# A decoder layer with 64 experts: expert results summed into the tokens by a matmul instead of through DRAM

### What does this kernel compute?

```python
def moe_ffn(h, w_router, router_bias, w_gate, w_up, w_down):
    ...
    wts = jnp.take_along_axis(scores, idx, axis=-1)
    wts = wts / jnp.sum(wts, axis=-1, keepdims=True)
    ...
    xs = t[row_tok].reshape(n_blocks, MOE_BLOCK, d)
    def expert_block(args):
        xb, e = args
        hid = jax.nn.silu(xb @ w_gate[e]) * (xb @ w_up[e])     # D_EXPERT = 256
        return hid @ w_down[e]
    ys = lax.map(expert_block, (xs, blk_e)).reshape(n_rows, d)
    out = jnp.zeros((n_tok, d), h.dtype).at[row_tok].add(ys * row_w[:, None].astype(h.dtype))
    return out.reshape(b, s, d)

# around it: x2 = x2 + gate2 * moe_ffn(h2); out = rms_norm(x2, final_norm_w)
```

### Which lines change?

`scatter`, the DRAM tensor `y_dram` and the read-back are gone. For each step VectorE builds `spread` (128 rows x 512 tokens: the pair's weight where the row belongs to the token, else 0). One step late, TensorE multiplies it with the step's results (4 tiles of tokens x 2 halves of 512 columns, eight matmuls into two PSUM banks in turn) between turning the next rows and turning the hidden rows, and VectorE adds each product to `x2` after it has made the hidden rows. The sum of the last step comes after the loop. `yb` is one buffer instead of two, gate/up uses one PSUM bank instead of two, and the list of a step's rows holds the weight beside the token; it is made in two sums instead of one.

```diff
@@ sync
-            for s in range(2):
-                sp.wait_ge(y_stored[s], 16 * ((n_valid + 1 - s) // 2))
-            for i in range(NT):
-                for s in range(2):
-                    if i >= 2:
-                        sp.wait_ge(x3_ready, i - 1)
-                    sp.dma_start(yg[2 * (i % 2) + s], y_dram[T * s + P * i:T * s + P * i + P, :]).then_inc(yg_loaded[i % 2], 16)
@@ gpsimd
+            pool.wait_ge(ranked, 1)
+            pool.iota(iota_tok, pattern=[[1, T]], base=0, channel_multiplier=0, allow_small_or_imprecise_dtypes=True).then_inc(tok_iota, 1)
...
-            def scatter(q, s, n):
-
-                pool.wait_ge(y_ready, 2 * q + 2)
-                pool.tensor_copy(step_dst[s][:], row_list[:, bass.ds(q + LIST_STEP, 1)]).then_inc(ids_ready, 1)
-                pool.wait_ge(ids_ready, n + 1)
-                pool.sem_inc(passed)
-                pool.indirect_dma_start(out=y_dram, out_offset=bass.IndirectOffsetOnAxis(ap=step_dst[s][:], axis=0),
-                                        in_=yb[s], in_offset=None, bounds_check=2 * T - 1, oob_is_err=False)\
-                    .then_inc(y_stored[s], 16)
@@ tensor
+            list_sum(bank[2], 0)
+            list_sum(proj_ps[1], 1)
...
+            def add_up(q):
+
+                pe.wait_ge(spread_ready, q + 1)
+                pe.wait_ge(y_ready, 2 * q + 2)
+                for o, (i, half) in enumerate(SUM_ORDER):
+                    if not (isinstance(q, int) and q == 0 and o < 2):
+                        pe.wait_ge(added, 8 * q + max(o - 1, 0))
+                    pe.matmul(SUM_BANK[o % 2][:], spread[:, P * i:P * i + P], yb[:, 512 * half:512 * half + 512], start=True, stop=True)\
+                      .then_inc(summed, 1)
+
             def step(q, s):
...
-                            mm = pe.matmul(GU_BANK[s % 2][BLK * c:BLK * c + BLK, :], xgT[s % 2][:, k, BLK * c:BLK * c + BLK],
+                            mm = pe.matmul(GU_BANK[BLK * c:BLK * c + BLK, :], xgT[s % 2][:, k, BLK * c:BLK * c + BLK],
...
                 turn_rows(q + 1, (s + 1) % AHEAD)
+                if not (isinstance(q, int) and q == 0):
+                    add_up(q - 1)
                 pe.wait_ge(hid_ready, q + 1)
...
+            add_up(pe.value_load(n_steps_u[0:1, 1:2], min_val=MIN_STEPS - 1, max_val=N_STEP - 1))
@@ vector
+            def add_rows(q, which):
+
+                for o in which:
+                    i, half = SUM_ORDER[o]
+                    part = x2[:, i, 512 * half:512 * half + 512]
+                    dve.wait_ge(summed, 8 * q + (o + 1))
+                    dve.tensor_tensor(part, part, SUM_BANK[o % 2][:], ALU.add).then_inc(added, 1)
+
+            def step_dve(q):
                 dve.wait_ge(gu_act, q + 1)
-                dve.tensor_tensor(e_hid, e_act, GU_BANK[s][:, F_EXP:2 * F_EXP], ALU.mult).then_inc(hid_ready, 1)
-                if not first:
-                    dve.wait_ge(y_stored[s], 8 * (q - s))
+                dve.tensor_tensor(e_hid, e_act, GU_BANK[:, F_EXP:2 * F_EXP], ALU.mult).then_inc(hid_ready, 1)
+                if not (isinstance(q, int) and q == 0):
+                    add_rows(q - 1, range(2 * NT))
+                dve.tensor_copy(row_now, row_vals[:, bass.ds(q, 1), :].rearrange("p b v -> p (b v)")).then_inc(now_ready, 1)
+                dve.wait_ge(now_ready, q + 1)
+                dve.tensor_scalar(spread, iota_tok, row_now[:, 0:1], row_now[:, 1:2], ALU.is_equal, ALU.mult).then_inc(spread_ready, 1)
                 for half in range(2):
                     c = slice(512 * half, 512 * half + 512)
                     dve.wait_ge(down_done, 2 * q + half + 1)
-                    dve.tensor_tensor(yb[s][:, c], bank[4 + half][:], bc_gate2[:, c], ALU.mult).then_inc(y_ready, 1)
+                    dve.tensor_tensor(yb[:, c], bank[4 + half][:], bc_gate2[:, c], ALU.mult).then_inc(y_ready, 1)
...
             for i in range(NT):
-                a, b = yg[2 * (i % 2)], yg[2 * (i % 2) + 1]
-                dve.wait_ge(yg_loaded[i % 2], 32 * (i // 2 + 1))
-                d(dve.scalar_tensor_tensor(x2[:, i, :], a, pair_s[:, i, 0:1], x2[:, i, :], ALU.mult, ALU.add))
-                d(dve.scalar_tensor_tensor(x2[:, i, :], b, pair_s[:, i, 1:2], x2[:, i, :], ALU.mult, ALU.add), x3_ready)
+                add_rows(n_last, range(2 * i, 2 * i + 2))
                 if i:
                     last_norm(i - 1)
             last_norm(NT - 1)
```

More of the change, by code:

```diff
@@ L95, in build @@
           w_router, router_bias, w_expert_gate, w_expert_up, w_expert_down, final_norm_w,
-          h2_dram, y_dram, stat_dram, weight_dram, mod_dram, out):
+          h2_dram, stat_dram, weight_dram, mod_dram, out):
     x_dram = x.rearrange("a (i p) d -> p (a i) d", p=P)
@@ L134, in build @@
         step_of_blk, col_of_blk = apart[0:N_EXP, 0:N_BLK].bitcast(F32), sb("col_of_blk", [N_EXP, N_BLK])
-        entry = sb("entry", [P, 2, 2, NT])
+        entry = sb("entry", [P, 2, NT])
         rows = sb("rows", [N_ROWS, P])
@@ L354, in build @@
         hidT = place("late", F_EXP).rearrange("p (j t) -> p j t", j=2)
-        yb = [place("late", D) for _ in range(2)]
+        yb = place("late", D)
         h2T = hT
@@ L367, in build @@
         hot = [gate_sb[:, 1, 256 * s:256 * s + 256].rearrange("p (i e) -> p i e", i=NT) for s in range(2)]
-        both_hot = place("late", NT * N_EXP).rearrange("p (i e) -> p i e", i=NT)
-        hot_sum = place("late", NT * N_EXP).rearrange("p (i e) -> p i e", i=NT)
+        iota_tok = place("late", T)
+        both_hot = iota_tok[:, 0:NT * N_EXP].rearrange("p (i e) -> p i e", i=NT)
+        hot_sum = iota_tok[:, NT * N_EXP:2 * NT * N_EXP].rearrange("p (i e) -> p i e", i=NT)
+        spread = gate_sb[:, 0, :]
         picked = place("late", NT * N_EXP).rearrange("p (i e) -> p i e", i=NT)
@@ L378, in build @@
         at_row = place("late", NT * N_EXP).rearrange("p (i e) -> p i e", i=NT)
-        pair_s = sm(8).rearrange("p (i s) -> p i s", i=NT)
+        pair_s = sm(8).rearrange("p (s i) -> p s i", s=2)
         pair_z = sm(4)
@@ L386, in build @@
         blk_new = place("late", N_BLK)[0:1].bitcast(U32)
-        n_steps_u = sb("n_steps_u", [1, 1], U32)
+        n_steps_u = sb("n_steps_u", [1, 2], U32)
         n_steps = sb("n_steps", [P, 4])
-        row_list = place("late", 2 * LIST_STEP).bitcast(U32)
+        row_list = place("late", LIST_STEP).bitcast(U32)
+        row_vals = place("late", 2 * LIST_STEP).rearrange("p (b v) -> p b v", v=2)
+        row_now = place("late", 2)
         in_row = xgT[1].rearrange("p k t -> p (k t)").rearrange("p (s i r) -> p s i r", s=2, i=NT)
         in_step = place("late", 2 * NT * LIST_STEP).rearrange("p (s i b) -> p s i b", s=2, i=NT)
-        list_term = place("late", 2 * NT * 2 * LIST_STEP).rearrange("p (s i v b) -> p s i v b", s=2, i=NT, v=2)
+        list_term = [place("late", 2 * NT * LIST_STEP).rearrange("p (s i b) -> p s i b", s=2, i=NT) for _ in range(2)]
         step_tok = [sb(f"step_tok{i}", [P, 1], U32) for i in range(AHEAD)]
-        step_dst = [sb(f"step_dst{i}", [P, 1], U32) for i in range(2)]
         step_of, row_of = (place("late", 2 * NT).rearrange("p (s i) -> p s i", s=2) for _ in range(2))
@@ L398, in build @@
         f_sq, f_var, f_std, f_rstd = sm(8), sm(8), sm(8), sm(8)
-        GU_BANK = (bank[2], bank[3])
+        GU_BANK = bank[2]
+        SUM_BANK = (bank[3], proj_ps[1])
+        SUM_ORDER = [(i, half) for i in range(NT) for half in range(2)]
         out_ring = [w_ring[1][:, D * i:D * i + D] for i in range(NT)]
-        yg = [w_ring[0][:, D * i:D * i + D] for i in range(4)]
         gate_done, gate_out, merge_done, merge_out = sem("gate_done"), sem("gate_out"), sem("merge_done"), sem("merge_out")
@@ L422, in build @@
         down_done, y_ready = sem("down_done"), sem("y_ready")
-        y_stored = [sem(f"y_stored{i}") for i in range(2)]
-        yg_loaded, x3_ready = [sem(f"yg_loaded{i}") for i in range(2)], sem("x3_ready")
+        tok_iota, now_ready, spread_ready = sem("tok_iota"), sem("now_ready"), sem("spread_ready")
+        summed, added = sem("summed"), sem("added")
         out_ready_, out_stored = sem("out_ready"), sem("out_stored")
@@ L580, in _ @@
                       allow_small_or_imprecise_dtypes=True).then_inc(consts_ready, 1)
-            pool.iota(entry[:, 0], pattern=[[0, 2], [P, NT]], base=-T, channel_multiplier=1,
-                      allow_small_or_imprecise_dtypes=True).then_inc(consts_ready, 1)
-            pool.iota(entry[:, 1], pattern=[[T, 2], [P, NT]], base=-2 * T, channel_multiplier=1,
+            pool.iota(entry[:], pattern=[[0, 2], [P, NT]], base=-T, channel_multiplier=1,
                       allow_small_or_imprecise_dtypes=True).then_inc(consts_ready, 1)
@@ L615, in _ @@
             n_valid = pool.value_load(n_steps_u[0:1, 0:1], min_val=MIN_STEPS, max_val=N_STEP)
-            pool.wait_ge(list_ready, 2)
+            pool.wait_ge(list_ready, 1)
             def gather(q, s, n):
@@ L641, in _ @@
```

(65 more changed lines are left out.)

### What did one profiled run look like?

The page is one execution under the profiler, slowest core; times in us unless marked ns, Lnnn a source line. Parts: engine busy times, 40 slices in busy tenths (PEclk is TensorE's granted clock), DMA queues, the critical chain, the costliest instruction groups (busy, mean ns, idle before and its releaser), DMA issues.

```text
span 1586.0 us, 14956 instructions
## 1 busy us (share of the span) xinstructions
PE 1350.2 (85%) x5502; PEld 653.1 (41%) x5502; DVE 415.9 (26%) x849; ACT 301.9 (19%) x581; POOL 64.4 (4%) x122
## 2 busy tenths in 40 slices
PE   5999998988899999999999999999983567767661
PEld 2444544434444555544455555644452122222120
DVE  1003334334463773300201023111254000000004
ACT  2114122222363231201302031100110000000002
POOL 2000000000000000000000010000001011101110
PEclk9999999988999999999999999999995888987996
DMA  9123232122131212112211212152116999999994
GB/s 347 54 83 129 107 106 87 34 93 106 55 118 41 80 41 79 67 53 71 89 53 55 92 44 78 48 191 93 60 54 245 407 380 394 388 414 357 401 397 165
DMA packets 98950, 244.00 MB, mean 154 GB/s; under 512 B 8912, under 2 KB 34768, under 8 KB 93776
## 3 DMA queue, kind: packets, MB, share of 16 engines
q1 hardware_dynamic: 92080, 229.95, 39.2%
q0 software_dynamic: 5904, 11.14, 2.0%
q10 hardware_dynamic: 912, 2.16, 0.4%
HBM read 303.45 MB, written 12.12 MB: 199 GB/s over the span
## 4 chain that ended last, share of the span: by engine, by line
PE 72%; DMA 14%; DVE 5%; SPq 4%; ACT 3%; issue 2%; ACTq 0%; DVEq 0%; POOLq 0%; POOL 0%
PE proj_ps L748 20%; PE proj_ps L765 14%; PE proj_ps L745 12%; DMA branchT<-in_w_expert_up 11%; PE proj_ps L770 7%; PE bank L1067 4%; PE bank L1016 3%; SPq L503 3%; DMA w_ring<-in_w_in 1%; PE bank L904 1%; PE bank L870 1%; PE bank L1082 1%; PE proj_ps L664 1%; PE bank L974 1%; PE bank L843 1%
## 5 line engine op out<-in xcount | busy, mean ns | idle before, releaser
L748 PE MATMUL proj_ps<-hT,w_ring 128*128 128x512 f32 x736 | 325.9, 603 | 2.7 <-DMA w_ring<-in_w_in 2.7
L765 PE MATMUL proj_ps<-hT,w_ring 128*128 128x512 f32 x512 | 226.1, 594 | 2.0 <-ACT arena L1135 1.1
L1067 PE MATMUL bank<-w_ring,arena 128*32 128x512 f32 x480 | 143.4, 753 | 84.5 <-DMA branchT<-in_w_expert_up 83.3
L748 PEld LDWEIGHTS proj_ps<-hT,w_ring 128*128 128x128 f32 x736 | 141.2, 194 | 180.0 <-issue 176.0
L745 PE MATMUL proj_ps<-w_ring,hT 128*128 128x512 f32 x448 | 199.0, 603 | 5.0 <-DMA w_ring<-in_w_in 2.8
L765 PEld LDWEIGHTS proj_ps<-hT,w_ring 128*128 128x128 f32 x512 | 95.7, 190 | 117.2 <-issue 113.2
L1067 PE MATMUL bank<-hT,arena 128*32 128x512 f32 x240 | 143.2, 753 | 0.0
L1067 PE MATMUL bank<-branchT,arena 128*32 128x512 f32 x240 | 143.2, 753 | 0.0
L745 PEld LDWEIGHTS proj_ps<-w_ring,hT 128*128 128x128 f32 x448 | 101.1, 227 | 100.4 <-issue 79.0
L770 PE MATMUL proj_ps<-branchT,w_ring 128*128 128x512 f32 x256 | 115.1, 592 | 0.0
L1067 PEld LDWEIGHTS bank<-w_ring,arena 128*32 128x32 f32 x480 | 31.7, 133 | 192.2 <-DMA branchT<-in_w_expert_up 99.3
(11 more groups left out here) (395 smaller groups left out, 1253.4 us busy)
## 6 DMA issues: line engine op xcount, KB each, us to landing
w_ring<-in_w_in SPq DMA_DIRECT2D x18, 2048.0 KB, 7.6
w_ring<-in_w_expert_gate SPq DMA_DIRECT2D x60, 512.0 KB
w_ring<-in_w_expert_up SPq DMA_DIRECT2D x60, 512.0 KB
arena<-in_w_expert_down SPq DMA_DIRECT2D x30, 1024.0 KB
branchT<-in_w_expert_down SPq DMA_DIRECT2D x30, 1024.0 KB
w_ring<-in_w_ada SPq DMA_DIRECT2D x10, 2048.0 KB, 9.3
w_ring<-in_w_in SPq DMA_DIRECT2D x16, 1024.0 KB, 5.2
hT<-in_w_expert_gate SPq DMA_DIRECT2D x30, 512.0 KB
```

The lines of the kernel that those rows point to most:

```text
L748: mm = pe.matmul(ps[:], w[:, k, P * m:P * m + P], hT[:, k, :], start=(k == 0), stop=(k == KD - 1))
L765: mm = pe.matmul(proj_ps[0][:], g_slot[slot][:, k, c0:c0 + P], hT[:, k, :], start=(k == 0), stop=(k == KD - 1))
L1067: mm = pe.matmul(GU_BANK[s % 2][BLK * c:BLK * c + BLK, :], xgT[s % 2][:, k, BLK * c:BLK * c + BLK], w_wide[c][:, :, k, :], start=(k == 0), ...
```

### How fast was the old version?

| | |
|---|---|
| time, median of 3 runs | 1586.06 us (1583.84 to 1586.77) |
| profiled execution: its own time, its span | 1587.97 us, 1586.0 us |
| busy share of the span: PE, DVE, ACT, POOL | 85%, 26%, 19%, 4% |
| 1400 to 1450 us (expert steps): PE busy, granted clock, DMA share | 33.26 us, 0.80, 0.99 (398 GB/s) |
| 1540 to 1560 us (last step, first of the tail): DMA share | 0.32 |
| 1560 to 1586 us (tail): PE, DVE, ACT busy | 0, 16.69, 6.58 us |

### What was expected?

The prediction took the DMA queues to bound the kernel where the change acts. It summed -6 us (stage), +5.7 us (last down later) and -14 us (end) to -14 us, so 1572 us, between 1561 and 1583 us.

### What happened to the run time?

About level: a run takes 0.41% more time than it did.

The time went from 1586.68 to 1592.19 us (medians of 7 runs each, measured together; before 1583.09 to 1590.06, after 1590.62 to 1594.01), a ratio of 1.0041 with a 95% interval of 1.0030 to 1.0051. The kernel became 0.4% slower; its profiled execution has a span of 1591.6 us. What was forecast to save 14 us cost 5.5.

The account below looks back on a forecast made before the run.

Parts of the forecast that it names:

- What the sums cost the stage: Expert steps: PE grows to about 20 to 22 us a step; heavy steps hide it, 4.5 us taken back for the others.
- light steps: Expert steps that load only two experts: they last 17 us before the change and were forecast to turn PE-bound.
- The price of the sum: Each expert step: eight matmuls at 0.44 us on PE, eight adds at 0.69 us on DVE; PE passes them after 5.7 us.
- The rest of the chain: PE's work in an expert step before the change: about 15 to 17 us, with turns and waits for ACT and DVE.
- What the DMA queues would give back: Expert steps: 4.2 MB of scatter removed, at about 400 GB/s some 10.5 us, if DMA stays the limit.
- Where the sum stands: Last step: its down starts up to 5.7 us later, as the previous step's sum stands ahead of it: +5.7 us.
- The end: After the last down: 32.1 us become about 18 us, with tiles of about 3.5 us: -14 us.
- The named way to the other side: Expert steps: hand-overs make the sum cost 10 us, stage grows some 35 us, about 1605 us; slower was given 0.08.

### Why the forecast of a gain was wrong

The main cause of the outcome: the eight products of the sum put 7.4 us into TensorE's chain in each expert step, between its gate/up and its down products, and the stage of the expert steps has room for that only in the steps whose weight loads are long. With the sums inside the loop left out, the stage took 293.9 us; with them 320.5 us; before the change 310.6 us. So the sums cost 26.5 us there, and the rest of the change, the scatter left out, gave 16.7 us. That makes the +9.9 us of the stage. The forecast had 4.5 us and 10.5 us, so -6.

- **What the sums cost the stage: the step that failed.** The forecast let TensorE's chain of a step grow to 20 to 22 us, said that the light steps of 17 us turn PE-bound, and took back 4.5 us for all of them, where the sums cost 26.5 us. By its own numbers each light step loses 3 to 5 us, so 4.5 us pays for one or one and a half, and there are six. The six steps that took 16.0 to 18.9 us before took 19.8 to 21.1 us after, +17.5 us in all. The eight longer ones gave only 7.6 us. That the short steps are what turns the sign was shown by taking them away: with every weight load done, so that all steps are long, the changed kernel was 20.0 us faster than the kernel before with the same edit (1711.2 against 1731.2 us), though TensorE was busy 61 us longer in the stage.
- **The price of the sum: too low, and made up for by luck.** The forecast took a group's busy time over the count of its records, 0.44 us, for one 128x512 product. But a float32 product stands as two records, so it takes two times 0.43 us: 0.86 us at full clock. With VectorE's adds cut to 64 columns, the products stood exactly 0.86 us apart, 6.9 us for eight; the wait for an add behind two banks brings them to 7.4 us, where the forecast had 5.7. The clue was in the page of before, in the group of the output projection, which has 64 products (8 tiles of output by 8 of the contraction) and counts 128:

```profile
L1016 PE MATMUL bank<-w_ring,arena 128*128 128x512 f32 x128 | 55.5, 593 | 1.6 <-DVE arena L1532 1.6
```

The Trainium skill, page "FP8 and Floating Point Precision", section "TensorE Precision Notes", says that true float32 takes four passes through the array; the 0.86 us here agree with an estimate from it, 4 x 512 columns at 2.4 GHz, 0.85 us. The rest of the chain erred the other way: it was put at 15 to 17 us and was 12.5 us in a short step after the change (19.9 less 7.4), where the granted clock was 1.00 (0.87 over the stage before, 0.95 after). So the whole chain, 19.9 us, came out at the lower edge of the 20 to 22 us, and the forecast of the stage does not fail by this price.
- **What the DMA queues would give back: right in kind, too small.** The forecast was 10.5 us for 4.2 MB at 400 GB/s. The kernel without sums in the loop was 16.7 us shorter in the stage than the one before, and with every load done the stage went from 454.3 to 437.1 us, 17.1 us less. The rate of what was left rose too: 391 to 399 GB/s, and 405 to 411 GB/s.
- **Where the sum stands: left out of the sum of the stage.** The forecast counted the place only for the last step. The down products release the down weights' buffers, and a single buffer for each means that the load for the next step is issued only then; the queue that issues it waited 34.3 us for down before and 92.5 us after, and DMA's share in the stage was 1.00 before and 0.94 after. With the same sum moved ahead of the second gate/up half, it waited 33.7 us for down, but 70.0 us for gate/up where that had been 27.2 us, and DMA's share was 0.96. The kernel took 1580.9 us, faster than before by 0.45% (0.27 to 0.63%) and 13.4 us below the changed kernel. So the same work in another place gives the forecast's sign. A short step still took all of its PE time, 21.0 us, and the eight long ones shrank by 12.2 us; that DMA loads for them during the short steps is the reading of the waits and of the DMA share, not shown by itself. In that order also the last step's sum no longer stands ahead of the last down.
- **The end: right in kind, too small.** Without the read-back, the time behind the last down fell from 32.1 to 22.3 us, not to 18. The four tiles of the end follow at most 3.3 us apart, where 3.5 was forecast, but the first comes late: the last sum starts after 1.8 us without any work, and its second and third products took 1.7 and 1.9 us in the chain, for 0.86 at full clock, with a granted clock of 0.50 from 1573 to 1576 us. And the previous sum ahead of the last down takes 7.4 us where 5.7 were counted; from the last SiLU to the end of down it is 6.5 us more. From the SiLU of the last step to the end, the kernel is 3.3 us faster instead of 8.3.
- **The named way to the other side** was that the hand-over between TensorE and VectorE might stretch the sum to 10 us. The sign turned, but not by that: the hand-over is 0.5 us of the 7.4.

What stays open: how the 26.5 us of the sums divide exactly between their work and their place. Moving the sum, with all its work kept, took back 6.9 us of the stage and 6.8 us at the end; the other 19.7 us of the stage remain in that order. Nor is the cost where one would look for it: against the kernel without sums in the loop, the six short steps are 9.0 us longer and the eight long ones 17.5 us. A cheaper sum in the better place, which would price the work alone, was not tried. Nor was a second `yb` or a second gate/up bank with the sums in the loop; with the sums left out, having one of each cost the stage nothing that shows.

### What carries over to other kernels?

A stage with a DMA share of 1.00 and a mean step above the compute chain (22.2 us before, against a chain of 19.9 us after) can still lose by added work, when loads differ from step to step and buffers are single: compare the new chain with each step, the shortest above all, not with the mean one, and count the short ones. Where added work can stand in more than one place, ask what each place delays: here the same sum ahead of the second gate/up half instead of ahead of down was worth 13.4 us. Before a matmul is priced from a group, count how many of them the program issues: the float32 products stand twice here, the transposes once.

### What was not expected of the hardware?

- Leaving out the scatter of 4.2 MB gave more time than its bytes: the DMA rate in the stage rose by 1.5 to 2% with it (391 to 399 GB/s, 405 to 411 GB/s), at a share of 1.00 to 1.02 in all four. Whether that comes from those writes, and from which property of them, was not tried.
- Less work gave back little time: cutting the sum's products from 512 to 64 columns took 3 us out of a sum, but the down products right behind them went from a mean of 594 to 864 ns a record. In one short step the granted clock stood at 0.50, its lower level, 1.2 GHz instead of 2.4 GHz, for their start, behind a thin sum in which TensorE was busy 2.75 of 4 us. The stage gained 5.1 us, where 3 us in each of six short steps would be 18. The Trainium skill, page "TensorE: Matmul & The Clock Gate", section "Part 1: The HAM clock gate", says that the clock gate goes by how busy the array has been recently; the trace agrees in that step: 0.50 behind the thin sum, 1.00 behind the whole one, in which TensorE worked without a break.
